# A hybrid decoder layer: the mixer step in another order, with scalings on another engine

### Which function is being tuned?

```python
def gated_delta_rule(q, k, v, g, beta):          # 4 heads x 128
    ...
    m = jnp.where(strict, jnp.einsum("bnhid,bnhjd->bnhij", k_beta, k) * decay, 0.0)
    sol = lax.linalg.triangular_solve(m, rhs, left_side=True, lower=True, unit_diagonal=True)
    ...
    def step(state, xs):
        v_new = u_i - jnp.einsum("bhck,bhkv->bhcv", w_i, state)
        o = jnp.einsum("bhck,bhkv->bhcv", q_i, state) + jnp.einsum("bhij,bhjv->bhiv", a_i, v_new)
        state = state * cd_i[..., None, None] + jnp.einsum("bhck,bhcv->bhkv", k_i, v_new)

def hgrn2_recurrence(q, k, v, log_f):            # 4 heads x 64
    def step(state, xs_i):
        bcum = jnp.einsum("bhsk,ts->bhtk", lf_i, tri)
        o_inter = jnp.einsum("bhck,bhkv->bhcv", q_i * jnp.exp(bcum), state)
        ...
        o = o_inter + jnp.einsum("bhts,bhsv->bhtv", scores, v_i)
        state = jnp.exp(last[:, :, 0, :])[..., None] * state + jnp.einsum(
            "bhsk,bhsv->bhkv", k_i * jnp.exp(last - bcum), v_i)

sb_o = rms_norm(sb_o, sb_gain)
dn_o = rms_norm(dn_o, dn_gain) * jax.nn.silu(split_heads(dn_z, DN_HEADS))
hg_o = rms_norm(hg_o, hg_gain) * jax.nn.sigmoid(split_heads(hg_g, HG_HEADS))
x = x + jnp.concatenate([sb_o, dn_o, hg_o], axis=-1) @ w_out
```

### What does the change do?

- The diagonal's score products move from the last of four groups to the first; the channels of chunk t+2 are then loaded after that group rather than after all four.
- The softplus (ScalarE) and its VectorE part run for chunk t+2 at the end of a step, instead of for t+1 at its start.
- The distances between decays (ScalarE) move out of `decays` to the start of a step.
- Two finishing operations of four fused multiplies on VectorE become four scaled copies on ScalarE and one multiply on VectorE. The stick-breaking finish is now the previous chunk's.
- The gated state is kept in a compact tile, updated by two VectorE operations instead of four, and spread into the block-diagonal tile by two ScalarE copies. Its product becomes four of half width.
- On TensorE key times key stands before the gated state's product, no longer behind it. VectorE's list is reordered.

```diff
+        LEVEL_OF = (LEVELS,) + tuple(range(LEVELS))
...
             def load_channels(c):
-                reach(e, "h_p", 4 * (c - 1))
+                reach(e, "h_p", 4 * (c - 2) + 1)
...
                 for n in range(2):
-                    lv = 2 * q + n
+                    lv = LEVEL_OF[2 * q + n]
...
-                                dst = bank(2 + hh)[keys, g * 256 + n * 64:]
+                                dst = bank(2 + hh)[keys, g * 256 + n * P:]
...
                 for g in range(2):
-                    mm = e.matmul(bank(6)[:, g * P:(g + 1) * P], kdt[:, g, :], hv[:, g * P:(g + 1) * P], start=True, stop=True)
+                    for hh, rows in enumerate(HALVES):
+                        h = 2 * g + hh
+                        mm = e.matmul(bank(6)[rows, g * 64:(g + 1) * 64], kdt[:, g, rows], hv[:, h * 64:(h + 1) * 64], start=True, stop=True)
...
                     pack(u, 6)
+                if live(v):
+                    key_key(v)
                 if live(t, NT - 1):
                     gated_state(t)
-                if live(v):
-                    key_key(v)
...
+            def gated_scaled(c):
+                e.wait_ge(sems["hg_r"], 2 * c + 2)
+                reach(e, "mt_done", 2 * c)
+                for h in range(4):
+                    ins = e.activation(mix[:, SBW + DNW + h * HGD:SBW + DNW + (h + 1) * HGD], bank(7)[:, h * HGD:(h + 1) * HGD], ACT.Copy, scale=r_hg[:, h:h + 1])
+                ins.then_inc(sems["hg_scaled"], 1)
+
+            def attended_scaled(c):
+                e.wait_ge(sems["pb_loaded"], 16 * (c + 1))
+                e.wait_ge(sems["pre_act"], 5)
+                reach(e, "mt_done", 2 * c - 1)
+                for h in range(SBH):
+                    cols = slice(SB_AT - 2 * DNW + h * SBD, SB_AT - 2 * DNW + (h + 1) * SBD)
+                    ins = e.activation(mix[:, h * SBD:(h + 1) * SBD], pb[:, cols], ACT.Copy, scale=r_sb[:, c, h:h + 1])
+                ins.then_inc(sems["sb_scaled"], 1)
+
+            def state_spread(c):
+                e.wait_ge(sems["hs_new"], c + 1)
+                for n, rows in enumerate((slice(0, 64), slice(64, P))):
+                    ins = e.activation(hstate[rows, :, rows], hs_new[rows, :, :], ACT.Copy)
+                ins.then_inc(sems["hs_wide"], 1)
...
                 act(egr[:, :, :], gr[:, :, :], ACT.Exp, "egr")
+
+            def distances(c):
+                e.wait_ge(sems["gr_loaded"], 16 * (c + 1))
...
                 if live(s):
                     gated_squares(s)
-                if live(u):
-                    softplus(u)
-                if live(s):
                     gated_lengths(s)
+                    gated_scaled(s)
                 if live(u):
                     inverse(u, 0)
+                if live(v):
+                    distances(v)
...
+                if live(s, NT - 1):
+                    state_spread(s)
...
+                if 0 <= t < 4:
+                    out_high(e, 0, t)
                 if live(s):
                     high(s, 1)
-                if live(u):
+                if live(v):
+                    decays(v)
+                if live(u):
+                    inverse(u, 4)
                     spans(u, 3, 4)
-                    inverse(u, 4)
                 if live(t):
                     squares(t)
                     lengths(t)
-                if live(v):
-                    decays(v)
                 if live(t, NT - 1):
                     keys_turned(t)
                 if live(u):
                     inverse(u, 5)
                     whole_inverse(u)
-                if 0 <= t < 4:
-                    out_high(e, 0, t)
+                if live(v):
+                    softplus(v)
+                if live(t):
+                    attended_scaled(t)
...
             def step(t):
                 s, u, v = (t - 1, t + 1, t + 2)
-                if live(u):
-                    log_sigmoids(u)
                 if live(t):
                     residual(t)
                 if live(u):
                     pack(u, 1)
-                    running(u)
                 if t == NT:
                     out_add(e, 1)
+                if live(u):
+                    update(u, 1)
+                    running(u)
+                    pack(u, 2)
                 if live(s):
                     final_hg(s)
-                if live(u):
-                    update(u, 1)
                 if live(s, NT - 1):
                     gated_state(s)
+                if live(u):
+                    update(u, 2)
+                if live(s):
+                    final_sb(s)
                 if live(t):
                     take(t, 0)
-                if live(u):
-                    pack(u, 2)
-                    update(u, 2)
...
                 if live(t):
-                    final_sb(t)
                     take(t, 4)
+                if live(u):
+                    pack(u, 5)
+                if live(t):
                     take(t, 5)
-                if live(u):
-                    pack(u, 5)
                 if live(s):
                     low(s, 1)
-                if live(t, NT - 1):
-                    new_state(t)
                 if live(u):
                     update(u, 5)
                 if live(t):
                     take(t, 6)
-                if live(u):
-                    queries(u, 2)
-                if live(t):
                     take(t, 7)
+                if live(t, NT - 1):
+                    new_state(t)
...
                 if live(v):
                     with_decay(v)
+                if live(u):
+                    queries(u, 2)
+                    queries(u, 3)
+                if live(v):
+                    log_sigmoids(v)
                     scores(v)
```

More of the change, by code:

```diff
@@ L243, in trunk_program @@
         tb0 = carve(2 * 2, 64).rearrange("p (a z) c -> p a z c", z=2)
+        hs_new = carve(2, 64)
         tb1 = carve(2 * DNH, 64).rearrange("p (z h) c -> p z h c", z=2)
@@ L284, in trunk_program @@
                 f_ln hg_sq hg_r t_copied kdt vn act_high eb kde h_el dn_sq dn_r egr span
-                r xy tt hs_new f_log h_b h_sc e_cut act_low s_new h_qe h_fs m at0 fin_dn fin_hg fin_sb
+                r xy tt hs_new f_log h_b h_sc e_cut act_low s_new h_qe h_fs m at0 sb_scaled hg_scaled fin_dn fin_hg fin_sb
                 qd at vb gated h_dl t_init qb h_bk kd
@@ L308, in trunk_program @@
         again("last_done", "kk_done", NT)
+        again("hs_wide", "k_zero", 2)
         def reached(e, name, count):
@@ L1172, in load_rest @@
                 reach(e, "gated", c)
-                reach(e, "fin_sb", c)
+                reach(e, "sb_scaled", c)
                 e.dma_start(pb[:, :], tm_dram[c * P:(c + 1) * P, 2 * DNW:]).then_inc(sems["pb_loaded"], 16)
@@ L1252, in turn @@
                 if lv == 1:
-                    reach(e, "fin_hg", c - 1)
+                    reach(e, "hg_scaled", c - 1)
                 if lv == 3:
@@ L1279, in key_state @@
                     e.wait_ge(sems["tt"], NX)
-                    e.wait_ge(sems["zeroed"], 4)
+                    e.wait_ge(sems["zeroed"], 5)
                 for h in range(DNH):
@@ L1389, in gated_out @@
                 e.wait_ge(sems["h_sc"], NQ * (c + 1))
-                reach(e, "hs_new", c)
+                reached(e, "hs_wide", c)
                 if c < NT - 1:
@@ L1656, in step @@
                     inverse(u, 1)
+                if live(s, NT - 1):
+                    state_spread(s)
+                if live(u):
+                    inverse(u, 2)
                 if live(s):
@@ L1660, in step @@
                     from_start(u)
-                if live(u):
-                    inverse(u, 2)
                     spans(u, 0, 3)
@@ L1690, in beside @@
                     decays(0)
+                    distances(0)
                 if unit == 1:
@@ L1706, in beside @@
                     decays(1)
+                    distances(1)
                     to_end(0)
@@ L1711, in mixer_act @@
             out_lengths(e)
-            e.wait_ge(sems["zeroed"], 4)
+            e.wait_ge(sems["zeroed"], 5)
+            softplus(1)
             for t in range(NT + 1):
@@ L1758, in gated_state @@
                 e.wait_ge(sems["ho_done"], c + 1)
+                reached(e, "hs_wide", c)
                 for g in range(2):
[L1760 to L1764, removed]
+                    ins = e.scalar_tensor_tensor(out=hs_new[:, g, :], in0=hs_new[:, g, :], scalar=eb[:, c % 2, g, P - 1:P],
+                                                 in1=bank(6)[:, g * 64:(g + 1) * 64], op0=ALU.mult, op1=ALU.add)
                 ins.then_inc(sems["hs_new"], 1)
@@ L1779, in running, with take @@
                     e.tensor_tensor_scan(hb[:, g, :], ones[:, :], hls[:, g, :], 0.0, ALU.mult, ALU.add).then_inc(sems["h_b"], 1)
[L1781 to L1784, removed]
+            def take(c, m):
+                lv = LEVEL_OF[m]
+                e.wait_ge(sems["h_p"], 4 * c + m // 2 + 1)
```

(50 more changed lines are left out.)

### What did one profiled run look like?

How to read it: one execution, slowest core, us unless ns; L and a number is a source line. 1 busy time by engine, 2 the same in 40 slices (tenths; PEclk the granted TensorE clock), 3 DMA queues, 4 the chain that set the end, 5 groups by cost and what they waited for, 6 DMA issues and landing times.

```text
span 1389.9 us, 24260 instructions
## 1 busy us (share of the span) xinstructions
PE 1334.3 (96%) x9101; PEld 1110.0 (80%) x9101; DVE 783.0 (56%) x1171; ACT 591.8 (43%) x1403; POOL 674.5 (49%) x583
## 2 busy tenths in 40 slices
PE   5999999999999888888999999999999999999997
PEld 4777887978888777777888788888888888788886
DVE  5014635557354588785147955555555556665657
ACT  6234535444343556552133433333333334344445
POOL 3233324143253577660210876766666777654442
PEclk9999999999999999898999999999999999999999
DMA  5131312423226333514210245444554545886663
GB/s 183 33 104 50 104 61 79 126 65 120 64 78 158 115 101 91 172 56 156 61 31 1 83 130 162 148 161 157 174 174 144 174 144 205 300 276 192 189 195 121
DMA packets 160371, 178.60 MB, mean 128 GB/s; under 512 B 9520, under 2 KB 110464, under 8 KB 160256
## 3 DMA queue, kind: packets, MB, share of 16 engines
q1 hardware_dynamic: 160112, 176.53, 40.1%
q10 hardware_dynamic: 144, 0.52, 0.1%
HBM read 124.32 MB, written 52.71 MB: 127 GB/s over the span
## 4 chain that ended last, share of the span: by engine, by line
PE 85%; DVE 4%; issue 4%; ACT 3%; POOL 2%; DMA 1%; SPq 0%; DVEq 0%; ACTq 0%; POOLq 0%
PE banks L2416 9%; PE banks L2417 9%; PE banks L2418 9%; PE banks L353 6%; PE banks L355 6%; PE banks L354 6%; PE banks L2427 4%; PE banks L2429 4%; PE banks L2428 4%; PE banks L692 2%; PE banks L693 2%; PE banks L694 2%; PE banks L2108 2%; PE banks L2110 2%; PE banks L2109 2%
## 5 line engine op out<-in xcount | busy, mean ns | idle before, releaser
L2574 POOL TENSOR_TENSOR w_l<-area,w_h 128x512 fp32r<-128x512 f32 x119 | 175.5, 1480 | 180.0 <-ACT w_h L2469 135.0
L2574 POOL TENSOR_TENSOR w_l<-w_raw,w_h 128x512 fp32r<-128x512 f32 x100 | 140.5, 1406 | 99.7 <-ACT w_h L2524 50.3
L353 PE MATMUL banks<-act_h,w_h 128*128 128x512 f32 x352 | 141.4, 402 | 0.0
L355 PE MATMUL banks<-act_h,w_l 128*128 128x512 f32 x352 | 137.5, 391 | 0.0
L354 PE MATMUL banks<-act_l,w_h 128*128 128x512 f32 x352 | 137.3, 390 | 0.0
L341 POOL TENSOR_TENSOR w_l<-w_raw,w_h 128x1024 fp32r<-128x1024 f32 x24 | 59.4, 2478 | 142.5 <-ACT w_h L334 125.3
L2416 PE MATMUL banks<-act_h,w_h 128*128 128x512 f32 x320 | 124.5, 389 | 0.0
L2417 PE MATMUL banks<-act_l,w_h 128*128 128x512 f32 x320 | 124.5, 389 | 0.0
L2418 PE MATMUL banks<-act_h,w_l 128*128 128x512 f32 x320 | 124.5, 389 | 0.0
L2427 PE MATMUL banks<-w_h,act_h 128*128 128x512 f32 x308 | 120.1, 390 | 0.3 <-DVE act_l L2726 0.3
L2428 PE MATMUL banks<-w_l,act_h 128*128 128x512 f32 x308 | 119.9, 389 | 0.0
(11 more groups left out here) (316 smaller groups left out, 3353.3 us busy)
## 6 DMA issues: line engine op xcount, KB each, us to landing
w_raw<-in_w_in SPq DMA_DIRECT2D x22, 512.0 KB, 4.1
w_raw<-in_w_gate SPq DMA_DIRECT2D x22, 512.0 KB, 4.6
area<-in_w_up SPq DMA_DIRECT2D x22, 512.0 KB, 4.8
ff_wide<-in_w_down SPq DMA_DIRECT2D x22, 512.0 KB, 4.4
down_sums<-ff_wide SPq DMA_DIRECT2D x11, 1024.0 KB, 4.1
area<-in_x SPq DMA_DIRECT2D x8, 1024.0 KB, 8.0
projected_tm<-area SPq DMA_DIRECT2D x32, 256.0 KB, 2.4
hidden_sums<-area SPq DMA_DIRECT2D x6, 1024.0 KB, 4.2
```

The lines of the kernel that those rows point to most:

```text
L353: e.matmul(dst, w_h[:, b, k], act_h[:, k, cols], start=(k == 0), stop=False)
L355: mm = e.matmul(dst, w_l[:, b, k], act_h[:, k, cols], start=False, stop=(k == KT - 1))
L2574: e.tensor_tensor(slot(w_l, u), raw_use(u) if u < NU_FF else wd_raw(u - NU_FF), slot(w_h, u).bitcast(F32), ALU.subtract).then_inc(sems["fl ...
```

### How fast was the old version?

| | |
|---|---|
| time before, median of 3 runs | 1392.7 us (1391.06 to 1399.81) |
| the profiled execution | 1391.73 us, its span 1389.9 us |
| TensorE busy | 1334.3 us, 96% of the span |
| VectorE, ScalarE, GpSimd busy | 56%, 43%, 49% |
| chain that ended last | TensorE 85%, VectorE 4%, issue 4%, ScalarE 3% |
| mean granted TensorE clock | 0.985 of full speed |

### Faster or slower?

The edit cost 0.91% of the run time.

The changed kernel takes 1405.6 us (median of 5 runs, 1400.26 to 1408.44) against 1391.06 us before (median of 5 runs). The ratio on record, taken over the runs, is 1.0091 (95% interval 1.0065 to 1.0117), slower by 0.9%; the two medians alone give 1.0105. Two of the profiled executions further down ran at a lower granted clock than the other runs of their kernel and took longer (1514.0 and 1414.6 us), and no time or ratio counts them. The changed kernel's own profiled execution took 1405.2 us, with a span of 1403.4 us and a mean granted TensorE clock of 0.974 (0.985 before).

What follows compares the result with a forecast made beforehand. TensorE was taken to set the pace in the mixer's steps, busy about 21.5 of 24.4 us. Gains of 1.0 + 0.9 + 0.6 - 0.6 = 1.9 us a step, 13 us over about seven, gave 1380 us, range 1368 to 1392.

Steps and rivals of the forecast that it cites:

- about 0.9 us of 1.6 us a step back: TensorE's other waits, 1.6 us a step: about 0.9 expected back as new state and softplus's VectorE part move away.
- The mechanism that the prediction named for a slower end: Seam of two steps: VectorE waits for ScalarE's softplus and scalings, first products about 2.5 us late; about 1397 us.
- 0.6 us a step for the stick-breaking finish: Mix turn: the finish, behind the second inverse update, directly before the turn, is no longer covered; estimated loss 0.6 us.
- the wait of 1.0 us for ScalarE: Before the gated state's product: a queue on ScalarE behind the decays; about 1.0 us a step should go.
- the prediction's list of waits: TensorE's waits for five steps: 5.2 us before the inverse's products, 5.1 before the gated state's product, 2.6 before the turns.
- 0.6 us a step on TensorE's clock coming back: Key times key takes 1.92 us, key times query 1.11; if the gap closes, 0.6 of those 0.8 us come back.
- the gap that the prediction wanted closed: TensorE's wait before the gated state's product, to be filled by key times key; about 1.0 us a step should go.
- the 1.9 us a step forecast: Mixer steps: the summed gain, 1.0 + 0.9 + 0.6 - 0.6 us, over about seven steps 13 us.

### Why was the prediction wrong?

The prediction was 1380 us, from 1368 to 1392 us; the kernel takes 1405.6 us, slower by 0.9% where a gain was forecast.

**The main cause.** The change moves the last three query products of VectorE to the end of its step, so that they stand between two steps, at the seam. There they are ahead of the residual and of the masked copy that TensorE's next inverse update waits for. GpSimd runs three operations of its own at the same time. The three products take 2.49 us there, where they took 0.68 us in the kernel before, and TensorE waits 2.00 us before that update instead of 0.68 us, in five of the six steps after the first (1.47 us in the sixth). With the three products alone put back, the changed kernel takes 1382.8 us (ratio 0.9941 to the kernel before, where it had been 1.0091). With the three products alone moved in the kernel before, that one takes 1401.9 us, slower by 0.82%. The change without this move is a gain. Putting the products back gives more (22.8 us) than moving them costs (10.2 us); that difference was not taken apart.

**Why the three are slow.** GpSimd blocks them. With GpSimd's first operation at the seam moved to later in its list and VectorE's list untouched, they take 0.71 us and the kernel 1380.5 us. The Trainium skill, page "SBUF — State Buffer", section "SBUF: two separate sides", says that VectorE operations with two SBUF inputs share a port pair with GpSimd operations that read SBUF, and that the one that starts first holds it for its whole instruction while the other is fully blocked. The trace agrees: each of the three products starts while an operation of GpSimd runs and ends 0.15 us after it (492.39, 493.13 and 493.87 us against 492.24, 492.98 and 493.72 us).

**The step of the prediction that failed.** It expected about 0.9 us of 1.6 us a step back, because the new state and the softplus's VectorE part leave the places ahead of inverse updates. Both did leave. But it counted only what left the seam and not what the diff put there: the three query products, lines taken out of the middle of VectorE's step and added at its end, were not in the sum at all. So the waits that this term was taken from, before the inverse's updates and turns, rose from 1.6 to 2.4 us a step instead of falling to 0.7. The row that could have warned was in the trace before: the softplus's VectorE part, one operation at that very place, took 1.10 us while GpSimd worked, and takes 0.42 us where it stands now. The mechanism that the prediction named for a slower end had the place right, the seam, and put the lateness at 2.5 us, where the update's wait grew by 1.3 us. It took ScalarE's softplus and scalings for the cause, and they are not: no wait of VectorE for them shows at the seams between the steps.

**The mix turn.** The prediction charged 0.6 us a step for the stick-breaking finish, which now stands directly before the turn that needs it. The turn waits 0.9 to 1.4 us in each of six steps, about twice the term, and 4.3 us at the end of the mixer, which was not foreseen. The finish is a product of two SBUF operands, too: it took up to 1.08 us beside GpSimd and 0.42 us where it was moved to an earlier place. With this alone moved the changed kernel takes 1394.8 us. This is the second loss; the wait at the end of the mixer stayed in every run of the changed kernel (4.0 to 4.8 us).

**The gap at the gated state's product.** The prediction expected the wait of 1.0 us for ScalarE to go, since key times key fills it. It went, but key times key itself now waits 0.8 us, for VectorE's masked copies of the last score levels. So only some 0.2 us came back at this place. A wait of 0.26 us a step for ScalarE before an inverse update, which the prediction's list of waits leaves out, went too.

**The clock.** The prediction put 0.6 us a step on TensorE's clock coming back. In the changed kernel it did not: TensorE is busy for 21.8 us of a step on the mean of five, against 21.6 us before. With the query products and the stick-breaking finish both moved, the clock is 1.00 and the busy time 19.5 us. So the clock is worth about 2 us a step here, and key times key then runs in 1.13 us though it still waits 0.8 us: the gap that the prediction wanted closed was not by itself what kept the clock down. In the first step of the mixer the granted clock fell from 0.87 to 0.67. There ScalarE's distances, now at the front of the step, wait 4.16 us for a load, and the inverse copies stand behind them:

```profile
466.65 1.28 ACT L1668 ACTIVATE area<-area,gc 128x128 f32<-128x128 f32 x4 [4.16 <-DMA area<-decay_rows]
```

With the distances put behind the second inverse copy the kernel takes 1397.5 us, and the first step of the one execution that was profiled takes 22.8 us at a clock of 1.00 instead of 30.9 us. This queue explains a part of the loss; how large a part is not shown, since that step's clock also differed between two executions with the same order of work (0.67 and 0.82).

**What was right.** The gains of the reordering exist, and are larger than the 1.9 us a step forecast. With the query products and the finish both moved, a step takes about 21 us instead of 24.2 us, at full clock, and the kernel 1377.8 us (ratio 0.9906). Of these 3 us, about 2 are the clock's. How much each other part of the change gives was not run by itself, nor were the two moves run together with the distances moved.

### What carries over to other kernels?

When a change reorders an engine's list, write down for each critical seam what now stands ahead of the operation that others wait for, and not only what left it; an operation that is cheap where it was can cost three times as much beside another engine (here 2.49 us for 0.68 us). For a VectorE operation with both operands in SBUF, look up in the trace what GpSimd runs at that moment: moving GpSimd's operation was here as good a repair as moving VectorE's (1380.5 and 1382.8 us). And look at where the clock falls after each new wait, since a step can lose more there than in the wait. A diff shown in part can hide the lines that matter: go through the whole of it.

### What did the runs show of the hardware?

One query product of VectorE, an operation of 0.2 to 0.3 us, took 2.37 us beside a single GpSimd subtraction, and ended 0.15 us after it; TensorE's update behind it waited 0.92 us. VectorE's timeline in the changed kernel:

```profile
557.46 2.37 DVE L1757 TENSOR_TENSOR area<-area 128x128 f32<-128x128 f32 x1
```

GpSimd's:

```profile
557.31 2.37 POOL L669 TENSOR_TENSOR ff_l<-area,ff_h 128x1024 fp32r<-128x1024 f32 x1 [0.95 <-ACT ff_h L664]
```

The change moved this subtraction ahead of other work in GpSimd's list, in lines that the printed diff leaves out; what that costs alone was not run. One step earlier the product started 0.09 us before the subtraction and took 0.28 us.

The residual, an operation of VectorE that reads one operand from PSUM and one from SBUF, was not slowed: with the query products put back it took 1.13 us wholly beside GpSimd, and in the changed kernel 1.11 us with GpSimd idle.

TensorE's clock did not follow the waits simply. Two steps of the changed kernel with the same wait of 2.0 us at the seam ran at granted clocks of 1.00 and 0.88, and took 23.12 and 27.73 us. The slower one also waited longer at the mix turn (1.41 us against 0.93 us) and 0.92 us before a later update. What decides between them was not tried.
